# Moving the low-part subtractions of the FFN stage from VectorE to GpSimd

### What is the reference?

```python
up, new_ffn = causal_dwconv(rmsnorm(x, norm2_g) @ w_up, ffn_buf, ffn_dw_w, ffn_dw_b)  # width 3, D -> 2F, F = 2816
gate, val = jnp.split(up, 2, axis=-1)
x = x + (jax.nn.silu(gate) * val) @ w_down                                            # F -> D
...
y = rmsnorm(x, final_g)
```

### What does the change do?

The low parts of weights and gated activations in the FFN windows are computed by GpSimd instead of VectorE, in an order of its own. VectorE keeps convolutions, gating, adds and norms; it now does all twelve steps of a window before the eighteen adds, where two of them used to stand between the adds. TensorE's, ScalarE's and the DMA queue's programs are as before, and `steps` yields the same steps.

```diff
--- before.py
+++ after.py
@@ -1045,9 +1045,9 @@
             act.wait_ge(sems[0][parity], 32 * raw_count)
             act.activation(dst, wraw[:, parity, :], ACT.Copy).then_inc(sems[1], 1)
 
-        def make_lo(eng, sems, n, parity, dst, hi):
-            eng.wait_ge(sems[1], n + 1)
-            eng.tensor_tensor(dst, wraw[:, parity, :], hi.bitcast(F32), ALU.subtract).then_inc(sems[2], 1)
+        def make_lo(pool, sems, n, parity, dst, hi):
+            pool.wait_ge(sems[1], n + 1)
+            pool.tensor_tensor(dst, wraw[:, parity, :], hi.bitcast(F32), ALU.subtract).then_inc(sems[2], 1)
 
 
         with ExitStack() as c3:
@@ -1667,8 +1667,12 @@
 
                 def steps(i, last):
 
-                    own = [(i, tau, c) for tau in (1, 2, 3) for c in range(3)]
-                    return own if last else own + [(i + 1, 0, c) for c in range(3)]
+                    for tau in (1, 2, 3):
+                        for c in range(3):
+                            yield i, tau, c
+                    if not last:
+                        for c in range(3):
+                            yield i + 1, 0, c
 
                 block = c5b.enter_context(nc.Block())
 
@@ -1703,6 +1707,36 @@
                 @block.gpsimd
                 def _(pool):
                     pool.memset(up[:, :, 0:2], 0.0).then_inc(up_init, 1)
+
+                    def g_lo(i, j, c):
+                        pool.wait_ge(g_hi_done, 6 * i + 3 * j + c + 1)
+                        for x0, x1_, sh in pieces(c):
+                            n0 = sh - NCH[c][0]
+                            ins = pool.tensor_tensor(glo[:, j, x0:x1_], cvv[:, (3 * j + c) % 2, x0 + n0:x1_ + n0],
+                                                     ghi[:, j, x0:x1_].bitcast(F32), ALU.subtract)
+                        ins.then_inc(g_lo_done, 1)
+
+                    def window(i, slots):
+                        def prep(k):
+                            if k < len(slots):
+                                w_hi, w_lo = w_of[slots[k]]
+                                make_lo(pool, raw5, 6 * i + k, k % 2, w_lo, w_hi)
+
+                        prep(0)
+                        prep(1)
+                        g_lo(i, 0, 0)
+                        prep(2)
+                        g_lo(i, 0, 1)
+                        g_lo(i, 0, 2)
+                        prep(3)
+                        prep(4)
+                        for c in range(3):
+                            g_lo(i, 1, c)
+                        prep(5)
+
+                    with pool.Fori(0, NF - 1) as i:
+                        window(i, PREP5)
+                    window(NF - 1, LAST5)
 
                 @block.scalar
                 def _(act):
@@ -1841,46 +1875,15 @@
                         dve.wait_ge(cv_done, 12 * i + 6 * j + 3 + c + 1)
                         dve.tensor_tensor(cvv[:, x, 0:n], cvv[:, x, 0:n], cvg[:, c, 0:n], ALU.mult).then_inc(g_done, 1)
 
-                    def g_lo(i, j, c):
-                        dve.wait_ge(g_hi_done, 6 * i + 3 * j + c + 1)
-                        for x0, x1_, sh in pieces(c):
-                            n0 = sh - NCH[c][0]
-                            ins = dve.tensor_tensor(glo[:, j, x0:x1_], cvv[:, (3 * j + c) % 2, x0 + n0:x1_ + n0],
-                                                    ghi[:, j, x0:x1_].bitcast(F32), ALU.subtract)
-                        ins.then_inc(g_lo_done, 1)
-
-                    LO_AT = {(1, 1): 0, (1, 2): 1, (2, 0): 2, (2, 1): 3, (3, 1): 4}
-
-                    def weight_lo(i, k, s):
-                        w_hi, w_lo = w_of[s]
-                        make_lo(dve, raw5, 6 * i + k, k % 2, w_lo, w_hi)
-
-                    def window(i, slots, last=False):
+                    def window(i, last=False):
                         before = (i, 0, 2)
-                        for step in steps(i, last)[:10]:
+                        for step in steps(i, last):
                             if before[1] % 2 == 0:
                                 silu(before[0], before[1] // 2, before[2])
                             conv(*step)
-                            if before[1] % 2:
-                                g_lo(before[0], before[1] // 2, before[2])
                             if step[1] % 2:
                                 product(step[0], step[1] // 2, step[2])
-                            k = LO_AT.get(step[1:], 9)
-                            if k < len(slots):
-                                weight_lo(i, k, slots[k])
                             before = step
-                        if last:
-                            g_lo(before[0], before[1] // 2, before[2])
-
-                    def adds(i):
-                        for d in range(18):
-                            down_add(dve, d, i, dn_ready, dn_ev)
-                            if d in (5, 11):
-                                c = d // 6
-                                silu(i + 1, 0, c)
-                                conv(i + 1, 0, c + 1)
-                                if c == 0:
-                                    weight_lo(i, 5, PREP5[5])
 
                     def final_norm(t):
                         dve.wait_ge(fsd_done, t + 1)
@@ -1896,12 +1899,14 @@
                         if c:
                             silu(0, 0, c - 1)
                         conv(0, 0, c)
-                    window(0, PREP5)
-                    adds(0)
+                    window(0)
+                    for d in range(18):
+                        down_add(dve, d, 0, dn_ready, dn_ev)
                     with dve.Fori(1, NF - 1) as i:
-                        window(i, PREP5)
-                        adds(i)
-                    window(NF - 1, LAST5, True)
+                        window(i)
+                        for d in range(18):
+                            down_add(dve, d, i, dn_ready, dn_ev)
+                    window(NF - 1, True)
                     dve.wait_ge(cv_done, 12 * NF)
                     dve.wait_ge(up_tail, 8 * NF)
                     dve.wait_ge(fgain_in, 16)
```

### What did one profiled run look like?

How to read it: one execution, slowest core, us unless ns; L and a number is a source line. 1 busy time by engine, 2 the same in 40 slices (tenths; PEclk the granted TensorE clock), 3 DMA queues, 4 the chain that set the end, 5 groups by cost and what they waited for, 6 DMA issues and landing times. The chain is left out here.

```text
span 1768.7 us, 26979 instructions
## 1 busy us (share of the span) xinstructions
PE 1691.4 (96%) x9642; PEld 1571.0 (89%) x9642; DVE 1151.4 (65%) x1623; ACT 614.7 (35%) x1549; POOL 180.0 (10%) x103
## 2 busy tenths in 40 slices
PE   6899899879899999999998999999999999999998
PEld 6888788778788999989997999999999999999997
DVE  5468978858978523354447756766666566675667
ACT  6435545524544423421116412313122132231324
POOL 3210110110110111423322000000000000000000
PEclk9999999989999999999999999999999999999999
DMA  6220230230141352273221202101011011110102
GB/s 190 78 74 1 62 101 1 63 102 1 47 115 38 98 174 75 100 243 94 70 82 49 84 13 60 59 24 59 24 48 58 24 59 36 47 47 24 59 13 104
DMA packets 145885, 119.48 MB, mean 68 GB/s; under 512 B 6763, under 2 KB 130127, under 8 KB 145800
## 3 DMA queue, kind: packets, MB, share of 16 engines
q1 hardware_dynamic: 145800, 118.35, 21.8%
HBM read 95.83 MB, written 22.50 MB: 67 GB/s over the span
## 5 line engine op out<-in xcount | busy, mean ns | idle before, releaser
L1519 PE MATMUL bank<-h2hi,whi 128*128 128x364 f32 (+1 forms) x1056 | 347.6, 329 | 2.1 <-PEq L1525 2.1
L1519 PE MATMUL bank<-h2lo,whi 128*128 128x364 f32 (+1 forms) x1056 | 347.6, 329 | 0.0
L1519 PE MATMUL bank<-h2hi,wlo 128*128 128x364 f32 (+1 forms) x1056 | 347.6, 329 | 0.0
L1304 DVE TENSOR_TENSOR x<-bank,x 128x512 f32<-128x512 f32 x270 | 180.9, 688 | 166.7 <-PE bank L1294 161.6
L1519 PEld LDWEIGHTS bank<-h2hi,whi 128*128 128x128 f32 x1056 | 199.0, 188 | 2.7 <-issue 2.3
L1519 PEld LDWEIGHTS bank<-h2lo,whi 128*128 128x128 f32 x1056 | 199.0, 188 | 0.4
L1519 PEld LDWEIGHTS bank<-h2hi,wlo 128*128 128x128 f32 x1056 | 199.0, 188 | 0.0
L742 DVE SCALAR_TENSOR_TENSOR c_sb<-u,dww,c_sb 128x1118 f32<-128x1118 f32 x120 | 176.1, 1468 | 2.4 <-DVE c_sb L742 1.3
L1294 PE MATMUL bank<-whi,mhi 128*128 128x512 f32 x342 | 133.8, 391 | 2.8 <-DVE x L1304 1.5
L1294 PE MATMUL bank<-wlo,mhi 128*128 128x512 f32 x342 | 133.3, 390 | 0.0
L1294 PE MATMUL bank<-whi,mlo 128*128 128x512 f32 x342 | 133.3, 390 | 0.0
(11 more groups left out here) (192 smaller groups left out, 3649.9 us busy)
## 6 DMA issues: line engine op xcount, KB each, us to landing
wraw<-in_w_up SPq DMA_DIRECT2D x88, 256.0 KB, 3.2
wraw<-in_w_in SPq DMA_DIRECT2D x30, 512.0 KB, 5.2
wraw<-in_w_down SPq DMA_DIRECT2D x44, 256.0 KB, 2.7
scr_gate<-gst SPq DMA_DIRECT2D x11, 544.0 KB, 4.4
gch<-scr_gate SPq DMA_DIRECT2D x16, 364.0 KB, 4.0
xt<-in_x_prompt SPq DMA_DIRECT2D x8, 512.0 KB, 4.2
kpast<-in_cache_sb_k SPq DMA_DIRECT2D x16, 256.0 KB, 5.6
vpast<-in_cache_sb_v SPq DMA_DIRECT2D x16, 256.0 KB, 5.0
```

The lines of the kernel that those rows point to most:

```text
L1304: dve.tensor_tensor(y, bank[banks[d % len(banks)]][:, :], y, ALU.add).then_inc(down_ev, 1)
L1519: mm = pe.matmul(bank[(3 * tau + c) % 4][:, 0:c1_ - c0], w[:, ws], x[:, k, c0:c1_], start=(k == 0 and n == 0), stop=(k == KT - 1 and n == 2))
```

### What were the times without the change?

| | |
|---|---|
| measured time, median of 3 (lowest to highest) | 1770.48 us (1769.47 to 1770.48) |
| the profiled execution: its time, its span | 1770.48 us, 1768.7 us |
| busy over the span: TensorE, VectorE, ScalarE, GpSimd | 96%, 65%, 35%, 10% |
| up part of one window (1047.74 to 1095.63): busy TensorE, VectorE, ScalarE, GpSimd | 47.89, 30.46, 17.10, 0.00 us |
| down part of it (1095.63 to 1120.15): the same | 24.52, 16.37, 1.75, 0.00 us |
| mean of one in VectorE's groups: `make_lo` (128x1024), `g_lo` (128x364, some shorter), down add | 1.22, 0.44, 0.69 us |
| last 69.2 us (1699.51 to 1768.70): busy TensorE, VectorE, ScalarE | 60.91, 48.91, 26.94 us |

### Faster or slower?

Slower: a run takes 2.7% more time than it did.

The changed kernel took 1813.73 us (median of 4 runs, 1811.97 to 1814.46) against 1769.97 us before (4 runs): a ratio of 1.0266, 95% interval 1.0238 to 1.0293. It is slower by 43.8 us. The profiled span grew from 1768.7 to 1809.6 us, by 40.9 us. Three more executions of the changed kernel are on record outside this median: 1817.97, 1821.91 and 1822.14 us, at a mean granted clock of 0.977, 0.974 and 0.974 where the four had 0.980 to 0.982. They make the loss larger, not smaller.

What follows compares the result with a forecast made beforehand. The prediction took TensorE to bound the stage, with all moved work off its path; only the end of the kernel gains: 1770.5 - 1.1 = 1769.4 us, range 1768.3 to 1772.5.

Steps and rivals of the forecast that it cites:

- TensorE bounds the stage, and the moved work is off the path: FFN windows: TensorE busy throughout both parts; 10.8 us of VectorE subtractions per window become about 21 us on idle GpSimd.
- GpSimd and VectorE exclude each other on operations with two SBUF inputs: Between the two engines: a convolution step of 1.37 us took up to 3.56 us in the trace before the change.
- The new order leaves the adds 2.4 us to spare: Start of each down part: first add ends near 1171.1, the fifth down product needs its bank at 1173.5.
- GpSimd's last piece of a window ends 3 us before the adds, and the banks' slack of three up products absorbs the delays: End of each window's up part: GpSimd finishes some 3 us before the adds; up banks give up to three products' slack.
- The rival on the other side: Before each window's adds: exclusion delays VectorE 2.41 us beyond the slack in ten windows, about 1794 us; slower had chance 0.08.
- The end of the kernel gives 1.1 us back: Last down-projection: without two subtractions ahead, adds and final norms start up to 1.7 us earlier, winning at most 1.1 us.

### Why was the prediction wrong?

The kernel became 43.8 us slower because GpSimd's weight subtractions (2.4 to 2.8 us each, six in a window) kept VectorE's two-operand instructions waiting until they ended, and because the eighteen adds (VectorE's additions of the down products, which free TensorE's banks) now stood behind all of this lag, so that TensorE waited 3.2 us for a free bank in the down part of nearly every window, 31.1 us in all. In five windows its granted clock fell after the wait, which cost 8 us more. About 3 us of the delay stay unexplained, and the end of the kernel gave 1.1 us back; this adds up to the 40.9 us by which the profiled span grew. Both the held instructions and the new order are needed. With the new order alone the kernel took 1770.6 us, and with the subtractions on GpSimd in the old order 1768.9 us, against 1769.7 us before on the same chip. With each weight subtraction cut into four pieces of 256 columns, all else as changed, it took 1769.2 us: the length of one GpSimd instruction is what mattered. With the 364-wide subtractions alone on GpSimd it took 1769.0 us, with the weights' alone 1819.4 us.

The prediction was no change, 1769.4 us with a range up to 1772.5 us. Point by point:

- **TensorE bounds the stage, and the moved work is off the path: right.** Before, TensorE was busy for 47.89 of 47.89 and 24.52 of 24.52 us in the two parts of a window. The loss came by way of waits that this work caused, and of the lower clock after them.
- **GpSimd and VectorE exclude each other on operations with two SBUF inputs: right, and correctly read from a convolution row of 3.56 us instead of 1.37.** In the changed kernel 0.60 us became 2.4 to 2.8 us, and the held instruction ended 0.38 us after GpSimd's. The Trainium skill, "SBUF — State Buffer", section "Who interferes with whom", says that a VectorE instruction with two SBUF inputs contends with a GpSimd instruction that reads SBUF. By that rule the convolution's later steps and the product of gate and value must be held and the adds, with one input in PSUM, not; the traces agree (2.8 us at most against 0.60, and 0.694 against a median of 0.691). The same page, section "SBUF: two separate sides", calls it an exclusive lock for the whole instruction; the run with the pieces of 256 columns, where no VectorE row of the FFN windows was above 1.2 us, agrees.
- **The new order leaves the adds 2.4 us to spare: right for the order alone.** The prediction put the end of the last convolution 2.4 us after the down products begin; with the order alone the adds began 2.5 us after.
- **GpSimd's last piece of a window ends 3 us before the adds, and the banks' slack of three up products absorbs the delays: this step failed.** The prediction put the cost of the exclusion at nothing on this ground. The slack of the up banks did protect the up products, which never waited. But it only hides the lag, it does not remove it, and the bill comes at the adds, whose slack is 2.4 us. The lag of VectorE behind TensorE rose by 1.0 to 2.2 us with each of the first four weight subtractions, reached 7 us and stayed between 5 and 7.4 us to the end of the window. The last weight subtraction ended at 1253.3, 1.9 us after the down products had begun and not 3 us before the adds' time, and two more steps of VectorE followed. So the adds began 7.9 us after the down products where the banks allow 4.8.
- **Why it was not made good.** The prediction named no rate at which a late VectorE catches up. Its busy time before (30.46 us of the 47.89 us of an up part) looks like room for that, but much of its idle time is ScalarE's turn: VectorE makes the product, ScalarE rounds it and only then copies the next up product, and VectorE convolves that. Once behind, the two run in turn, at 3.9 us a step where a product is made (1242.03, 1245.94, 1249.85) and about 2.9 us where not (1254.81, 1257.71), while TensorE delivers one each 3.99 us. A step with a product wins back 0.1 us, one without 1.1. (In these steps with a product GpSimd's gated subtractions, too, held VectorE by 0.2 to 0.4 us.) Before, VectorE did its subtractions largely while it would have waited for ScalarE, and TensorE waited for none of it. With the last of the six weight subtractions back on VectorE the kernel took 1794.3 us: this earned 19.4 of the 43.8 us, more than a sixth of them. Between the two profiled executions about 12 us of it are shorter waits, which fits that the last one has the fewest steps left in which it could be made good, and 4.8 us are three windows fewer with the lower clock.
- **The rival on the other side was the right mechanism, under-sized and under-weighted.** It said that the exclusion delays VectorE beyond the slack in front of the adds, by 2.4 us in each of ten windows, 1794 us, and got 8% with all other ways to lose. The wait was 3.2 us in eight windows, 1.7 and 3.6 us in the other two. In five windows of ten the clock that TensorE was granted also fell after the wait, in the one looked at closely to a mean of 0.60 for 4 us, and cost 1.6 us, 8 us in all; the prediction did not have this term.
- **The end of the kernel gives 1.1 us back: right.** From the start of the last down part to the end of the span it took 32.1 instead of 33.3 us, as VectorE's adds began 2.9 us after its start (1780.38) and not 4.4, with the two subtractions in front of them gone.

What stays open: why the clock fell after every second wait of the changed kernel and not after the others of the same 3.2 us, and why it fell in eight windows of ten, and in six of them for longer (14 down products in 22.0 us), with only the weight subtractions on GpSimd. That run took 1819.4 us; three executions of the changed kernel on record, at a mean granted clock of 0.974 to 0.977 as against 0.976 to 0.979, took 1818.0 to 1822.1 us.

### What carries over to other kernels?

Work moved from VectorE to GpSimd is not gone from VectorE while both read SBUF: each long GpSimd instruction can hold one VectorE instruction for its whole length (0.60 us became 2.4 to 2.8 us here), so if it must go there, cut it to the length of VectorE's own instructions (pieces of 256 columns brought back all of the 44 us). Read slack at the tightest wait ahead (here four banks behind a row of adds) and with the rate at which a late engine catches up in its exchange with the others, not from its busy share. Put the work that frees a resource for the bounding engine in front of work that may run late.

### What did the runs show of the hardware that was not expected?

- The exclusion works both ways: GpSimd's subtraction of 2.39 us lasted 2.79 us when it was issued 0.07 us into a VectorE instruction.
- A `tensor_scalar` of VectorE, with one SBUF tensor and two per-partition scalars, was held as well: 0.47 us became 0.87 us beside GpSimd's subtraction of 0.97 us, and ended 0.20 us after it (1202.87 + 0.87 against 1202.56 + 0.98, in the run with only the gated activations on GpSimd). The Trainium skill, "SBUF — State Buffer", section "Who interferes with whom", lists this operation among those that can contend with GpSimd, when they run in a mode that takes both port pairs. The row of 0.87 us agrees that it is held; whether it ran in that mode no run shows.
- Cutting a 1024-wide GpSimd subtraction in four made GpSimd busier (pieces of 0.73 us alone, 0.95 us in the mean, against 2.59 us in the mean for the whole) and the kernel 44.6 us faster.
